# Expert stage rebuilt: weight units of one matrix and 512 columns, items of at most 192 tokens, two bodies in place of six

## The diff under test

The dense layer keeps its two full-size bodies and gets a branch of its own. The expert layer gets new buffers and new code. A unit is 512 columns of one matrix over half of the contraction (4 blocks of 128), four for w1 and w3 in a step, and w2 goes in two units; each has a slot of its own. An item has 6 steps, the last of 256 columns. Items hold at most 192 tokens, with a body for up to 128 and one for 129 to 192. The first three units of the next item are split in the last step of the present one. Both blocks' slots, gathers and scatters are for 128 and 64 rows. The routing tables grow from 16 to 24 segments.

```diff
+ITEM = P + HD
+PARTS = -(-SEQ // ITEM)
+NSEG = NE * PARTS
+UFF = 512
+STEPS = -(-D_FF // UFF)
+WIDTH = [min(UFF, D_FF - UFF * c) for c in range(STEPS)]
+PER_STEP = 6
+FIRST_13 = (1, 2, 3, 6)
+LAST_2 = (4, 5)
...
 # TensorE
-                  chunk(0, odd, first_=True)
-                  chunk(1, 1 - odd, second=True)
-                  with pe.Fori(1, NCH // 2) as two:
-                      chunk(two * 2, odd)
-                      chunk(two * 2 + 1, 1 - odd)
-                  chunk(NCH - 1, odd, final=True)
...
+                      def up(c, q, w, split):
+                          pe.wait_ge(f_lo, split)
+                          first_, last_ = q % 2 == 0, q % 2 == 1
+                          banks = (bank[4], bank[5]) if q < 2 else (bank[6], bank[4])
+                          for b in range(1 + two):
+                              if b and q == 0 and not (isinstance(c, int) and c == 0):
+                                  pe.wait_ge(gT_lo_done, g0 + c)
+                              if b and q == 2:
+                                  pe.wait_ge(silu_out[0], g0 + (c + 1))
+                              for kk in range(HK):
+                                  k = q % 2 * HK + kk
+                                  at = (first_ and kk == 0, last_ and kk == HK - 1)
+                                  if b:
+                                      both = e_xT[:, k, P:2 * P]
+                                      mm(banks[1][:, 0:w], both, e_w13_hi[:, q, kk, 0:w], start=at[0], stop=False)
+                                      last = mm(banks[1][:, 0:w], both, e_w13_lo[:, q, kk, 0:w], start=False, stop=at[1])
+                                      continue
+                                  last = three(banks[0][:, 0:w], e_xT[:, k, 0:P], e_xT[:, k, 2 * P:],
+                                               e_w13_hi[:, q, kk, 0:w], e_w13_lo[:, q, kk, 0:w], *at)
+                          last.then_inc(e_used13, 1)
...
+                      def turn_g(c, w):
+                          for b in range(1 + two):
+                              pe.wait_ge(gu_ready[b], g0 + (c + 1))
...
+                      for q in range(4):
+                          if q < 2:
+                              pe.wait_ge(x_lo, i * (KT // 2) + (3 + q))
+                          up(0, q, WIDTH[0], done + FIRST_13[q])
+                      turn_g(0, WIDTH[0])
+                      ups(1, WIDTH[1])
+                      for b in range(2):
+                          pe.wait_ge(y_out[b], i + START)
+                      downs(0, WIDTH[0], True)
+                      turn_g(1, WIDTH[1])
+                      with pe.Fori(2, STEPS - 1) as c:
+                          ups(c, UFF)
+                          downs(c - 1, UFF, False)
+                          turn_g(c, UFF)
+                      c, w = STEPS - 1, WIDTH[-1]
+                      ups(c, w)
+                      downs(c - 1, UFF, False)
+                      turn_g(c, w)
+                      e_turn_x(i + 1, 0)
+                      e_turn_x(i + 1, 1)
+                      pe.wait_ge(gT_lo_done, g0 + STEPS)
+                      down(0, w, done + (PER_ITEM + LAST_2[0]), False, False)
+                      e_turn_x(i + 1, 2)
+                      down(1, w, done + (PER_ITEM + LAST_2[1]), False, True)
+                      e_turn_x(i + 1, 3)
...
 # ScalarE
+                  def hi13(q, g, w):
+                      act.wait_ge(e_loaded13[q], g * 16 + 16)
+                      act.wait_ge(e_used13, g * 4 + (q - 3 + START))
+                      fn(e_w13_hi[:, q, :, 0:w], e_w13[:, q, :, 0:w], ACT.Copy).then_inc(f_hi, 1)
+                  def hi2(r, g, w):
+                      act.wait_ge(e_loaded2[r], g * 16 + 16)
+                      act.wait_ge(e_used2, g * 2 + (r - 1 + START))
+                      n = w // (2 * P)
+                      fn(e_w2_hi[:, r, 0:n], e_w2[:, r, 0:n], ACT.Copy).then_inc(f_hi, 1)
...
+                          step(c, UFF, UFF)
+                          hi13(3, g0 + c + 1, UFF)
+                          if two:
+                              part(c, UFF, True)
+                          hi2(0, g0 + c, UFF)
+                          hi2(1, g0 + c, UFF)
+                          turned(c, UFF)
...
 # VectorE
+                      def full_step(c, w, w_next, before):
+                          step(c, w, w_next, before)
+                          lo13(3, before + 4, w_next)
+                          if two:
+                              part(c, w, True)
+                              gate_part(c, w)
+                          lo2(0, before + 5, w)
+                          lo2(1, before + 6, w)
+                          turned(c, w)
...
 # every engine
-                  with pe.If(tokens > 0):
-                      with pe.If(tokens > P):
-                          with pe.If(tokens > P + HD):
-                              work(pair, odd, 2)
+                      with pe.If(tokens > 0):
+                          with pe.If(tokens > P):
+                              e_work(i, True)
                           with pe.Else():
-                              work(pair, odd, 2, True)
+                              e_work(i, False)
```

More of the change, by code:

```diff
@@ L432, in load_ffn, with load13, send13, load2 @@
                             f_loaded[s][part], 16)
[L434 to L441, removed]
+        def load13(q, expert, c, w, raw_free):
+            sp.wait_ge(f_lo, raw_free)
+            send13(q, expert, c, w)
+        def send13(q, expert, c, w):
+            sp.dma_start(e_w13[:, q, :, 0:w], moe13[q // 2][:, bass.ds(expert * KT + q % 2 * HK, HK), bass.ds(c * UFF, w)]
+                         ).then_inc(e_loaded13[q], 16)
+        def load2(r, expert, c, w, raw_free):
+            n = w // (2 * P)
+            sp.wait_ge(f_lo, raw_free)
+            sp.dma_start(e_w2[:, r, 0:n], moe2[:, bass.ds(expert * (NCH * FK) + c * 4 + r * n, n), :]
+                         ).then_inc(e_loaded2[r], 16)
         def load_w0(layer):
@@ L532, in _ @@
[L532 to L551, removed]
+              dense = (dense13, dense2, lambda part: slice(part * KT // 2, (part + 1) * KT // 2), 0)
@@ new lines, in _ @@
+              with sp.If(layer < 1):
+                  with sp.Fori(0, DENSE_ITEMS // 2) as pair:
+                      for odd in range(2):
+                          n = pair * PAIR + odd * NCH
+                          load_ffn(*dense[:2], n + 1, 1, (odd + 1) % 2, *dense[2:])
+                          with sp.Fori(1, NCH // 2) as two:
+                              load_ffn(*dense[:2], n + two * 2, two * 2, odd, *dense[2:])
+                              load_ffn(*dense[:2], n + two * 2 + 1, two * 2 + 1, 1 - odd, *dense[2:])
+                          load_ffn(*dense[:2], n + NCH - 1, NCH - 1, odd, *dense[2:])
+                          load_ffn(*dense[:2], n + NCH, 0, 1 - odd, *dense[2:])
+                  sp.nop()
@@ L609, in _ @@
         nc.gpsimd.iota(first_slots[:, :, 0], [[0, SLOTS // P + NB]], base=BIG_ID, channel_multiplier=0)
-        nc.gpsimd.tensor_copy(seg[:, 0:2, :], seg_i[:])
+        nc.gpsimd.tensor_copy(seg[:], seg_i[:])
         step(nc.gpsimd.tensor_copy(iota_e[:], iota_i[:]))
-        nc.gpsimd.tensor_scalar(seg[:, 2, :], seg[:, 0, :], float(NB), -float(SLOTS // P), ALU.mult, ALU.add)
         nc.gpsimd.tensor_scalar(iota_m[:], iota_e[:], -float(NE), None, ALU.add)
         nc.gpsimd.tensor_scalar(base_e[:], iota_e[:], float(SEQ), None, ALU.mult)
-        for half in range(HALVES):
-            nc.gpsimd.memset(base_p[:, :, half], float(half * NB * P))
+        for part in range(PARTS):
+            last = nc.gpsimd.memset(base_p[:, :, part], float(part * ITEM))
+        step(last)
         nc.gpsimd.iota(first_slots[:, 0:NT, 0], [[P, NT]], base=0, channel_multiplier=1)
[L619 to L624, removed]
+        step(nc.gpsimd.memset(first_slots[:, 0:NT, 1].bitcast(F32), 1.0))
         nc.gpsimd.nop().then_inc(setup_done, 1)
@@ L733, in gather @@
                                             bounds_check=SEQ - 1, oob_is_err=False).then_inc(x_gathered, 16)
-            if do_ffn:
[L736 to L754, removed]
-                    pool.nop()
[L756 to L762, removed]
@@ L1042, in _ @@
               pe.wait_ge(dest_ready, 1)
[L1043 to L1059, removed]
@@ new lines, in _, with e_turn_x, e_work, down @@
+              with pe.Else():
+                  for s_ in (e_used13, e_used2, gT_done):
+                      pe.sem_inc(s_, START)
+                  def e_turn_x(i, kk):
+                      if kk == 0:
+                          pe.wait_ge(x_gathered, i * 32 + (32 + X_0))
+                      if not isinstance(i, int):
+                          if kk >= 2:
+                              pe.wait_ge(x_lo, i * (KT // 2) + (kk - 1))
+                      elif kk >= 2:
+                          pe.wait_ge(x_lo, kk - 1)
+                      b_ = bank[(4, 6)[kk % 2]]
```

(140 more changed lines are left out.)

776 lines of the change are left out of this document (489 added, 287 removed).

## The computation

```python
def swiglu(h, w1, w3, w2):
    return (jax.nn.silu(h @ w1) * (h @ w3)) @ w2
...
def moe_ffn(h, w_router, w1, w3, w2):      # w1, w3: 8 x 1024 x 2816, w2: 8 x 2816 x 1024, float32
    logits = (xt @ w_router).astype(jnp.float32)
    top_v, top_i = lax.top_k(logits, TOP_K)
    gates = jax.nn.softmax(top_v, axis=-1)
    ...
    def expert_block(args):
        xb, e = args
        return swiglu(xb, w1[e], w3[e], w2[e])
    ...
    out = jnp.zeros((n_tok, d), h.dtype).at[tok_sorted].add(y_rows)
```

## Baseline

| | |
|---|---|
| median of 3 runs | 2368.12 us |
| the profiled execution's own time | 2376.05 us |
| its span | 2373.8 us |
| TensorE matmul busy | 2081.0 us (88%) |
| VectorE busy | 1341.7 us (57%) |
| ScalarE busy | 1115.6 us (47%) |
| mean granted TensorE clock, share of full | 0.928 |
| DMA, mean over the span | 177 GB/s |

### Its profile

The page is one execution under the profiler, slowest core; times in us unless marked ns, Lnnn a source line. Parts: engine busy times, 40 slices in busy tenths (PEclk is TensorE's granted clock), DMA queues, the critical chain, the costliest instruction groups (busy, mean ns, idle before and its releaser), DMA issues.

```text
span 2373.8 us, 29992 instructions
## 1 busy us (share of the span) xinstructions
PE 2081.0 (88%) x10562; PEld 1735.9 (73%) x10563; DVE 1341.7 (57%) x1499; ACT 1115.6 (47%) x1337; POOL 215.0 (9%) x208
## 2 busy tenths in 40 slices
PE   6988996998999399798749899899799897999993
PEld 5975885887888299588738788677678775887883
DVE  4535644544544344655348666687756586656662
ACT  3442424434434333443147555677645575555552
POOL 2132001001000103200110000101000100001000
PEclk9998997999999699889769899999999998999997
DMA  8120037565562831002189876799966598765760
GB/s 185 55 63 1 1 136 272 193 197 161 185 205 71 151 108 48 15 1 72 72 245 367 256 231 221 237 367 305 343 206 213 178 347 283 232 221 176 230 209 15
DMA packets 323091, 419.75 MB, mean 177 GB/s; under 512 B 34308, under 2 KB 286288, under 8 KB 322896
## 3 DMA queue, kind: packets, MB, share of 16 engines
q1 hardware_dynamic: 315888, 404.69, 53.5%
q0 software_dynamic: 7008, 12.65, 2.2%
HBM read 408.80 MB, written 18.97 MB: 180 GB/s over the span
## 4 chain that ended last, share of the span: by engine, by line
PE 82%; DVE 6%; ACT 4%; issue 4%; DMA 2%; POOL 1%; POOLq 0%; ACTq 0%; DVEq 0%; SPq 0%
PE bank L777 20%; PE bank L778 20%; PE bank L779 20%; PE bank L1072 3%; PE bank L1071 3%; PE bank L958 2%; PE bank L1084 2%; PE bank L1085 2%; PE bank L1099 2%; PE bank L1058 1%; PE bank L949 1%; PE bank L881 1%; PE bank L940 1%; PE bank L922 1%; ACT b_f_w_hi L1389 1%
## 5 line engine op out<-in xcount | busy, mean ns | idle before, releaser
L1919 DVE TENSOR_TENSOR b_f_w_lo<-b_f_w,b_f_w_hi 128x2048 fp32r<-128x2048 f32 x224 | 513.1, 2291 | 134.9 <-ACT b_f_w_hi L1389 122.5
L777 PE MATMUL bank<-b_f_w_hi,b_xT_hi 128*128 128x512 f32 x1056 | 432.7, 410 | 69.3 <-issue 39.1
L1389 ACT ACTIVATE b_f_w_hi<-b_f_w 128x2048 fp32r<-128x2048 f32 x224 | 428.4, 1913 | 24.2 <-DMA b_f_w<-in_moe_w_dram 22.6
L779 PE MATMUL bank<-b_f_w_hi,b_xT_lo 128*128 128x512 f32 x1056 | 420.1, 398 | 0.0
L778 PE MATMUL bank<-b_f_w_lo,b_xT_hi 128*128 128x512 f32 x1056 | 420.0, 398 | 0.0
L1915 DVE TENSOR_TENSOR b_f_w_lo<-b_f_w,b_f_w_hi 128x2048 fp32r<-128x2048 f32 x112 | 256.6, 2291 | 286.0 <-ACT b_f_w_hi L1386 286.0
L1386 ACT ACTIVATE b_f_w_hi<-b_f_w 128x2048 fp32r<-128x2048 f32 x112 | 214.4, 1915 | 207.5 <-PE bank L779 114.2
L777 PEld LDWEIGHTS bank<-b_f_w_hi,b_xT_hi 128*128 128x128 f32 x1056 | 203.4, 193 | 118.5 <-issue 43.5
L779 PEld LDWEIGHTS bank<-b_f_w_hi,b_xT_lo 128*128 128x128 f32 x1056 | 203.2, 192 | 44.8
L778 PEld LDWEIGHTS bank<-b_f_w_lo,b_xT_hi 128*128 128x128 f32 x1056 | 204.1, 193 | 40.0
L777 PE MATMUL bank<-b_f_w_hi,b_gT_hi 128*128 128x512 f32 x528 | 210.5, 399 | 0.0
(11 more groups left out here) (354 smaller groups left out, 3089.5 us busy)
## 6 DMA issues: line engine op xcount, KB each, us to landing
b_f_w<-in_moe_w_dram SPq DMA_DIRECT2D x356, 512.0 KB, 5.8
b_f_w<-in_moe_w_dram SPq DMA_DIRECT2D x89, 1024.0 KB, 5.9
b_f_w<-in_ffn_w_dram SPq DMA_DIRECT2D x92, 512.0 KB, 5.0
b_f_w<-in_ffn_w_dram SPq DMA_DIRECT2D x23, 1024.0 KB, 5.0
b_w_raw<-in_w_in_dram SPq DMA_DIRECT2D x6, 1552.0 KB, 6.6
b_wo_raw<-in_w_out_dram SPq DMA_DIRECT2D x8, 1024.0 KB, 7.3
b_w_raw<-in_w_in_dram SPq DMA_DIRECT2D x4, 1560.0 KB, 9.5
b_w_raw<-in_w_in_dram SPq DMA_DIRECT2D x4, 1536.0 KB, 16.3
```

What stands on the lines that cost most here:

```text
L777: mm(dst, ah, bh, start=start, stop=False)
L779: return mm(dst, al, bh, start=False, stop=stop)
L1389: fn(f_w13_hi[:, s, ks].rearrange("p k a n -> p (k a n)"), f_w13[:, s, ks].rearrange("p k a n -> p (k a n)"), ACT.Copy).then_inc(f_hi, 1)
L1919: tt(f_w13_lo[:, s, ks].rearrange(flat), f_w13[:, s, ks].rearrange(flat), f_w13_hi[:, s, ks].bitcast(F32).rearrange(flat), ALU.subtract).t ...
```

## A guess before measuring

TensorE was taken to bound the expert stage, DMA close behind. Savings of 55 us (waits 40, slow clock 15) against 69 us of costs (new waits 60, clock 6, tables 3) gave about +14 us: 2382 us, range 2338 to 2415.

## On the chip

Slower: a run takes 0.74% more time than it did.

The change makes the kernel slightly slower: 2386.89 us (median of 4 runs, 2385.61 to 2394.04) against 2369.8 us (median of 4 runs), a ratio of 1.0074 with a 95% interval of 1.0046 to 1.0102.

The account below looks back on a forecast made before the run.

Parts of the forecast that it names:

- Turned activations: In items over 128 tokens, TensorE's second-block up product waits for the transposed activations: 1.8 us lost in each of 5 steps.
- The gate of step 0: Step 0 of larger items: no down products before the turn, partial sum behind the last unit's split; about 5.7 us lost.
- Waits at the entries: At or near item entries, TensorE's waits for issue, transposed x and split weights shrink by about 40 us.
- Slow clock: In the expert stage: some 15 us of slow clock saved after the removed gaps, some 6 us added by new waits.
- The arithmetic stays: Expert stage: same column counts, splits and 8 items, so only stalls and the slow clock behind them can change.
- One-block items: Items of one block, which have none of the new waits, fall from about 107 us to 100.
- the forecast's way to a time that is not slower: Expert stage: one-block items fall to 100 us and stalls in larger items come out at half, giving about 2338 us.
- Larger routing tables: The larger routing tables cost about 3 us.

## Looking back

### Why the prediction was right, and which of its terms were not

The forecast was 2382 us, 14 us slower, by two sums that nearly cancel: less waiting where an item is entered, more waiting inside the items of more than 128 tokens. The change cost 17.1 us (2369.8 to 2386.9 us). Most of the waits were foreseen well; the slow clock came out with the wrong sign, and the forecast's ground that the arithmetic stays, so that only stalls and the slow clock can change, missed 15.7 us of TensorE's own work. What made up for these lay in parts that the forecast had at nothing.

**The main cause of the slowdown is the order of work in ScalarE's and VectorE's queues in the items of two blocks.** The turned activations are copied behind the second w2 unit's split, which can't start until the down products just before have ended, and TensorE's next product needs those copies. With the copies moved ahead of that split, and nothing else changed, the new kernel took 2342.2 us, 44.7 us less, and TensorE's waits on them fell from 29.2 to 1.6 us. With the second block's gate in step 0 moved ahead as well it took 2328.8 us, 1.8% faster than the kernel before (ratio 0.9818). So the new units, the two bodies and the 192-token items, taken together, are not slower in themselves, though one part of them is: the transposes of x, below.

The Trainium skill says in "TensorE: Matmul & The Clock Gate", section "Architectural detail: the array is 16× 32×32, not 1× 128×128", that the queues of ScalarE and VectorE are strictly first in, first out. The timeline of one step of the last item agrees: copies whose data was ready at about 2302.1 us started at 2303.24 us on ScalarE and 2305.45 us on VectorE, when the split ahead of them was through.

Term by term:

- *Turned activations, 1.8 us lost in each of 5 steps, 36 us in all.* 29.2 us measured. The chain was right: 5.4 us forecast from the last down product to the last copy, 5.4 us measured in a middle step. TensorE's work in between was 3.9 us rather than 3.6, so a middle step loses 1.5 us. The last full step loses 2.8 us, since the products ahead of the wait are only 256 columns wide. The first of the five loses next to nothing, as the 5.8 us wait just before it gives the splits time; when that wait was cut to 2.4 us, it lost 2.7 us.
- *The gate of step 0, 5.7 us in each of four items.* 5.8 us, 23.2 in all. It isn't an independent term: with it alone shortened to 2.4 us each the kernel gained 5.4 us, which is not clear of noise, and with the other order mended first 13.4 us.
- *Waits at the entries, 40 us less.* 52.8 us less measured: 16.9 to 0 for x, and 57.9 to 22.0 for issue and weights together, whose split between the two names changes from kernel to kernel. The forecast missed that one-block items now wait for their own gate in step 0, as no down products of an earlier step stand before the turn: 4.1 us became 15.4.
- *Slow clock, 15 us saved and 6 us paid.* This step failed: 9 us less were forecast and about 5 us more came. The lower clock (1.2 of 2.4 GHz) was granted for 88.6 us of the stage before and 83.7 us after, a mean of 0.96 in both, but TensorE worked through 50.8 us of it before and 60.6 us after. At that clock its products of 512 columns start 0.43 us apart, at full clock 0.23 us, so about half of such time is lost; that is an estimate from these rows. With both orders mended it worked 35.0 us at the lower clock, and 13.8 us of busy time were gone. So the new waits brought slow clock back to TensorE's work, where the forecast had the entries give back more.
- *The arithmetic stays, so nothing but stalls and the clock changes.* This ground failed too. The columns of the products are the same, but TensorE was busy 16.5 us longer, about 5 us of it by the clock. The transposes of x, 144 in both kernels, took 34.6 us after and 18.9 us before (start to start, waits left out). Before, four of one shape followed each other 0.12 us apart; after, 128-row and 64-row ones alternate, 0.20 to 0.26 us apart at full clock. In all six kernels of the new layout that were traced they took 34.5 to 35.0 us, with the better orders too. So what the new place of these transposes saved in waits (16.9 us) their new shape took back almost whole. That the alternation is the cause is read from the rows; no kernel with another order was run.
- *One-block items, in the forecast's way to a time that is not slower: from about 107 to 100 us.* They took 111.0 us on average before and 107.8 us after. How the 2338 us of that way add up the forecast doesn't say.
- *Larger routing tables, 3 us.* From the rounding of the destinations to the first x transpose it took 29.8 us before (1180.7 to 1210.5) and 37.1 us after (1170.1 to 1207.2): 7.3 us. The five big operations of the item table account for 1.7 us (0.42 to 0.76 us each); the rest wasn't taken apart. The other kernels of the new layout took 35.7 to 37.5 us here.
- *Not in the forecast: the tail, 14.2 us shorter.* The kernel before walked through four empty rounds of its item loop on every engine, jumping over large bodies each time, and the program waited for the last engine to finish. With the loop cut to the 8 rounds that hold tokens the old kernel took 2358.0 us instead of 2371.5, and its tail (from the first scaling of the last item's result to the end of the span) 20.5 us instead of 34.8, the same as the new one's 20.6. The new kernel's five empty rounds took VectorE about 1.6 us each, the old one's four about 5.3 us; that the size of the bodies makes this difference is an argument, as no run isolated it. The Trainium skill explains in "Runtime: NRT & Kernel Launch", section "Instruction fetch mechanics", that a taken branch to code outside the window that has been fetched makes the engine wait for that code. The old kernel's trace agrees, as far as it shows the fetching: its only DMA traffic in the last 20 us is 13 packets of instructions.
- *Not in the forecast: 10.6 us before the expert stage is routed* (1180.7 to 1170.1 us). 8.0 of them lie in the second dense item (196.0 to 188.0 us), whose one wait of 5.9 us for issue is gone and whose granted clock rose from 0.98 to 1.00. The five other traces of the new layout, with the same code up to there, have this point at 1167.8 to 1175.7 us, and one more of the old at 1178.8 us, so the saving is anything from 3 to 13 us. No run isolated it; that the dense code now stands alone, with fewer branches, is an argument only.

So in the profiled executions the stage lost 35.0 us (27.7 in the items, 7.3 ahead of them) where 14 were forecast, and 24.8 us outside it (10.6 before, 14.2 behind) went the other way unforeseen: 10.2 us between two spans, 17.1 us between the medians. The direction and the two new waits behind it were right. That the total came within 5 us of the forecast is partly luck, as the two errors cancelled.

### What to carry to other kernels

When work is regrouped into units with slots of their own, write down for every engine what stands ahead of each short operation in its queue and when *that* may start: a 1 us copy behind a split that waits for a buffer is as late as the buffer. A wait shortened alone by 13.8 us came back for the most part at the next operation of the same queue (5.4 us gained), and was worth about its full length once that one was mended (13.4 us). Equal column counts don't make equal work: look at the starts of small matmuls of alternating shapes too (15.7 us here). A loop over a possible number of items can cost its empty rounds on the slowest engine (13.5 us here), so look at the end of the trace, where no engine is busy.

### What the runs showed of the hardware

- Jumping over code isn't free: four empty rounds with three large bodies in each cost 13.5 us of the kernel's time (2371.5 to 2358.0 us with the loop cut to the rounds that hold tokens), while the new kernel's five empty rounds over smaller bodies leave a tail (20.6 us) as short as with no empty round at all (20.5 us).
- Transposes on TensorE of one shape (128x128) started 0.12 us apart, those that alternate between 128 and 64 rows 0.20 to 0.26 us apart, at full clock: 18.9 against 34.6 us for 144 of them.
- Taking the two new kinds of wait away gained more than their length. With both orders mended they fell by 39.8 us (from 52.4 to 12.6 us), and the stage by 62.1 us: TensorE's other waits fell by 8.5 us, and 13.8 us of busy time vanished, as it worked 35.0 us at the lower clock in place of 60.6 us (mean granted clock 0.98 in place of 0.96).
- The rows of w1 and w3 are read in pieces of 2048 bytes in place of 1024, and the packets of the whole kernel fell from 323,091 to 237,596. In the same one-block item the DMA share went from 1.00 at 336 GB/s to 0.95 at 347 GB/s: more moved in less busy time of the DMA engines. How much of the 13 us that the four one-block items gained comes from that was not isolated.
